# Weights in 8 KB rows, x loads without pauses, memory tiles moved behind fillers, and bias pieces beside a projection, in a hybrid attention layer

### What is the reference?

```python
def reference(x, mem, ...):                      # x (8, 2048, 1024), mem (8, 256, 1024), all float32
    h = _rmsnorm(x, pre_norm)
    parts = jnp.split(h @ w_in, split_at, axis=-1)   # w_in (1024, 11264)
    # A: three groups of 8 heads of 64, dilations 1, 4, 16: rotary on q and k, banded attention,
    #    group outputs combined by softmax of their log-sum-exps
    # B: 8 heads of 64, 8 x 16 neighbourhood on the 32 x 64 grid, with a bias per head
    out_b = neighbourhood(parts[9], parts[10], parts[11], na_rpb)
    # C: 4 heads of 128, cross-attention into 256 memory tokens
    k_m, v_m = jnp.split(_rmsnorm(mem, mem_norm) @ w_mem_kv, 2, axis=-1)
    # gates (silu) on each branch, three branch projections, sigmoid merge, one output projection
    y = sum(gates[:, :, b] * ((out[b] * silu(g[b])) @ w_branch[b]) for b in range(3))
    return x + _rmsnorm(y @ w_out, post_norm)
```

### What does the change do?

The host lays each weight block out as 128 rows of 8 KB, in the order in which the slot holds it; before, one load read 1 KB rows (2 KB rows for w_br and w_out) out of the matrix. The x loads no longer wait for weight loads, and the weight loads are allowed behind other x tiles. The q and k projections of the first window stand earlier in the list. The memory tiles are normalised and transposed three filler groups later. The gain of the memory norm is loaded with tile 15, where the mask and the first rotary table already were, instead of with tile 17. Each bias piece goes in one entry with the third projection of its block.

```diff
-    w_in = din("w_in", [D, NIN])
-    w_mem = din("w_mem", [D, 1024])
-    w_br = [din("w_br%d" % b, [512, D]) for b in range(3)]
-    w_out = din("w_out", [D, D])
+    w_in = din("w_in", [NIN // 256, 128, 2048])
+    w_mem = din("w_mem", [4, 128, 2048])
+    w_br = din("w_br", [6, 128, 2048])
+    w_out = din("w_out", [4, 128, 2048])
...
-        spec(name, w_in[:, c0:c0 + 256], 8)
+        spec(name, w_in[c0 // 256], 8)
...
-    todo += [(it, qk_group(0, 0, tb)) for tb, it in enumerate((10, 11, 14, 18))]
-    todo += [(it, qk_group(0, 1, tb)) for tb, it in enumerate((15, 16, 17, 19))]
+    todo += [(it, qk_group(0, 0, tb)) for tb, it in enumerate((8, 9, 13, 18))]
+    todo += [(it, qk_group(0, 1, tb)) for tb, it in enumerate((11, 12, 15, 19))]
     todo.sort(key=lambda e_: e_[0])
-    GATE = {3: 0, 9: 1, 13: 2}
-    P.allow(2, after=5)
-    P.allow(3, after=10)
-
-    def x_load(tt):
-        if tt in GATE:
-            P.add("xgate", w=P.weights(("A00v", "A00q", "A00k")[GATE[tt]]))
+    P.allow(2, after=3)
+    P.allow(3, after=7)
+    for tt in range(NX):
         P.add("xload", tt=tt)
-    for tt in range(NX):
-        x_load(tt)
...
-        if it == 15:
-            P.allow(5, after=15)
+        if it == 12:
+            P.allow(4, after=12)
         if it + NX < 18:
-            x_load(it + NX)
+            P.add("xload", tt=it + NX)
...
-    with_ = {0: [("xnorm", 16)], 1: [("xnorm", 17)], 2: [("xtrans", 16)], 3: [("xtrans", 17)]}
+    with_ = {3: [("xnorm", 16)], 4: [("xnorm", 17)], 5: [("xtrans", 16)], 6: [("xtrans", 17)]}
...
-        if n == 4:
-            P.allow(len(P.specs), after=15)
+        if n == 0:
+            P.allow(len(P.specs), after=17)
...
             if pair < 3:
-                dense.insert(2, lambda: bias_piece(pair + 1, b))
+                dense[2] = both(dense[2], lambda: bias_piece(pair + 1, b))
...
-                e.dma_start(out=ring[s][:, 0:nch * src.shape[1]].rearrange("p (c n) -> p c n", c=nch),
-                            in_=src.rearrange("(c p) n -> p c n", p=128)).then_inc(s_w[s], 16)
+                e.dma_start(out=ring[s][:, :], in_=src).then_inc(s_w[s], 16)
...
-                    e.dma_start(out=wbs[b], in_=w_br[b][:, 512:1024].rearrange("(c p) n -> p c n", p=128)
-                                ).then_inc(s_wb, 16)
+                    e.dma_start(out=wbs[b].rearrange("p c n -> p (c n)"), in_=w_br[2 * b + 1]).then_inc(s_wb, 16)
...
-                if tt == 17:
+                if tt == 15:
                     e.dma_start(out=gbm, in_=g_mem[:, :]).then_inc(c_sem["gmem"], 16)
-                if tt == 15:
...
-            elif kind == "xgate":
-                sp.wait_ge(s_w[a["w"]["slot"]], a["w"]["loaded"])
...
+def weight_blocks(w, cols):
+    w = np.asarray(w, dtype=np.float32)
+    k, n = w.shape
+    return np.ascontiguousarray(w.reshape(k // 128, 128, n // cols, cols).transpose(2, 1, 0, 3).reshape(n // cols, 128, -1))
```

More of the change, by code:

```diff
@@ L350, in build @@
     spec_in("B0q", OFF_B)
-    spec("KM0", w_mem[:, 0:256], 8)
-    spec("VM0", w_mem[:, 512:768], 8)
-    spec("VM1", w_mem[:, 768:1024], 8)
+    spec("KM0", w_mem[0], 8)
+    spec("VM0", w_mem[2], 8)
+    spec("VM1", w_mem[3], 8)
     spec_in("B0k", OFF_B + 512)
-    spec("KM1", w_mem[:, 256:512], 8)
+    spec("KM1", w_mem[1], 8)
     for hf in range(2):
@@ L371, in build @@
                 if nh == 0 and i == 0:
-                    spec("WB%d" % b, w_br[b][:, 0:512], 4)
+                    spec("WB%d" % b, w_br[2 * b], 4)
     for nh in range(2):
         for i in range(2):
-            spec("WO%d%d" % (nh, i), w_out[512 * i:512 * i + 512, 512 * nh:512 * nh + 512], 4)
+            spec("WO%d%d" % (nh, i), w_out[2 * nh + i], 4)
     P.allow(1)
@@ L900, in weights @@
             src, nch = P.specs[w["spec"]]
-            return ring[w["slot"]][:, 0:nch * src.shape[1]].rearrange("p (c n) -> p c n", c=nch)
+            return ring[w["slot"]][:, :].rearrange("p (c n) -> p c n", c=nch)
         def bank_empty(counts):
@@ L1560, in make_in_maps @@
     shared = dict(c)
[L1561 to L1566, removed]
+    shared["w_in"] = weight_blocks(w_in[0], 256)
+    shared["w_mem"] = weight_blocks(w_mem_kv[0], 256)
+    shared["w_br"] = np.concatenate([weight_blocks(w[0], 512) for w in (w_branch_a, w_branch_b, w_branch_c)])
+    shared["w_out"] = np.ascontiguousarray(np.stack([weight_blocks(np.asarray(w_out[0])[512 * i:512 * i + 512], 512)
+                                                     for i in range(2)], axis=1).reshape(4, 128, 2048))
     shared["g_pre"] = f(np.broadcast_to(np.asarray(pre_norm[0])[None, :], (128, D)))
```

### Where does the old version spend its time?

One profiled execution on the slowest core, in us unless ns is written; L12 is line 12 of the kernel. 1 busy time (PEld: TensorE's weight loads), 2 busy tenths in 40 slices (PEclk: granted clock), 3 DMA queues, 4 the chain that ended last, 5 costly groups with the idle time before them and its releaser, 6 DMA issues.

```text
span 1019.7 us, 17835 instructions; the slowest of 8 cores (1010.4 to 1019.7 us)
## 1 busy us (share of the span) xinstructions
PE 951.6 (93%) x6160; PEld 478.7 (47%) x6160; DVE 424.0 (42%) x635; ACT 487.5 (48%) x736; POOL 212.4 (21%) x190
## 2 busy tenths in 40 slices
PE   2786999999999999999999899999999999999996
PEld 2554646655556655534344333333444444444443
DVE  3523235555433554543434245454222222222376
ACT  4653674445565445565656456565222222222333
POOL 0020000000221011221112132424543353333100
PEclk9898999999999999999999999999999999999999
DMA  8794424434625155553422941526555054020295
GB/s 213 198 199 86 102 40 71 62 60 81 110 48 92 35 93 98 126 99 62 68 63 47 129 82 23 77 41 85 104 93 63 1 64 62 2 40 1 85 312 202
DMA packets 93655, 89.62 MB, mean 88 GB/s; under 512 B 16256, under 2 KB 79744, under 8 KB 92928
## 3 DMA queue, kind: packets, MB, share of 16 engines
q0 software_dynamic: 55200, 30.41, 24.1%
q1 hardware_dynamic: 38368, 58.07, 22.3%
HBM read 100.71 MB, written 8.55 MB: 107 GB/s over the span
## 4 chain that ended last, share of the span: by engine, by line
PE 81%; DMA 9%; DVE 3%; ACT 3%; issue 2%; SPq 1%; POOL 0%; DVEq 0%; ACTq 0%; POOLq 0%
PE psall L961 29%; PE psall L1055 16%; PE psall L939 9%; PE psall L1067 8%; PE psall L1081 5%; PE psall L988 4%; PE psall L1014 3%; DMA ring<-w_in 3%; PE psall L974 2%; PE psall L999 2%; DMA scr_f<-cB 2%; ACT pt L1155 2%; DMA arena<-arena 1%; DMA accd<-x 1%; PE psall L1023 1%
## 5 line engine op out<-in xcount | busy, mean ns | idle before, releaser
L961 PE MATMUL psall<-hT,ring 128*128 128x512 bf16 x1536 | 364.3, 385 | 0.0
L961 PEld LDWEIGHTS psall<-hT,ring 128*128 128x128 bf16 x1536 | 142.2, 99 | 175.6 <-issue 26.5
L1155 ACT ACTIVATE pt<-psall 128x1024 bf16<-128x1024 f32 (+3 forms) x176 | 167.8, 953 | 39.2 <-PE psall L974 21.8
L1055 PE MATMUL psall<-hT,ring 128*128 128x512 bf16 x768 | 181.4, 379 | 1.8 <-DVE arena L1246 1.8
L1184 ACT ACTIVATE arena<-psall,mb_sb 128x512 f32<-128x512 f32 x96 | 66.0, 687 | 178.7 <-PE psall L1055 178.7
L1305 DVE TENSOR_TENSOR arena<-psall,arena 128x512 f32<-128x512 f32 x96 | 66.4, 691 | 183.1 <-PE psall L1067 176.7
L939 PE MATMUL psall<-ring,hT 128*128 128x256 bf16 x1024 | 126.5, 280 | 12.7 <-DVE hT L1233 12.4
L1133 ACT ACTIVATE arena<-psall 128x512 bf16<-128x512 f32 x128 | 76.4, 597 | 115.9 <-PE psall L961 115.8
L939 PEld LDWEIGHTS psall<-ring,hT 128*128 128x128 bf16 x1024 | 106.1, 116 | 28.7 <-issue 17.7
L1055 PEld LDWEIGHTS psall<-hT,ring 128*128 128x128 bf16 x768 | 75.0, 98 | 92.6 <-issue 2.5
L1340 POOL DMA_DIRECT2D ring<-w_in x44 | 39.3, 896 | 353.3 <-PE psall L939 146.5
(11 more groups left out here) (90 smaller groups left out, 851.2 us busy)
## 6 DMA issues: line engine op xcount, KB each, us to landing
ring<-w_in POOLq DMA_DIRECT2D x44, 512.0 KB, 8.3
out<-hT SPq DMA_DIRECT2D x16, 512.0 KB, 4.4
arena<-arena SPq DMA_DIRECT2D x96, 64.0 KB, 2.6
accn<-x SPq DMA_DIRECT2D x8, 512.0 KB, 6.4
accd<-x SPq DMA_DIRECT2D x8, 512.0 KB, 6.3
accd<-scr_a SPq DMA_DIRECT2D x8, 512.0 KB, 5.9
arena<-scr_f SPq DMA_DIRECT2D x32, 128.0 KB, 3.3
arena<-scr_f SPq DMA_DIRECT2D x16, 256.0 KB, 5.3
```

Source lines behind the costliest of these rows:

```text
L961: m = e.matmul(o, lhsT=wv[:, c, col:col + 128], rhs=hT[:, c, j["tb"] * 512:(j["tb"] + 1) * 512], start=(c == 0), stop=(c == 7))
L1055: m = e.matmul(bank(b0), lhsT=wv[:, c, a["nc4"] % 2 * 128:a["nc4"] % 2 * 128 + 128], rhs=hT[:, c, sl], start=(c == 0), stop=(c == 7))
L1155: e.activation(out=ps[j["ip"]][:, :, lo:hi], in_=sv[:, :, lo:hi], func=AF.Exp, scale=sc_c if kind == "scoreC" else 0.125).then_inc(s_exp, 1)
```

### What were the times without the change?

| | before |
|---|---|
| time, median of 3 runs | 1017.78 us (1017.66 to 1020.63) |
| profiled execution, its own time | 1020.74 us |
| its span on the slowest core (core 3) | 1019.7 us |
| spans of the 8 cores | 1010.4 to 1019.7 us |
| TensorE matmul busy | 951.6 us (93%) |
| VectorE, ScalarE, GpSimd busy | 424.0, 487.5, 212.4 us |
| DMA packets, written | 93,655, 89.62 MB |
| of these on the weight queue | 55,200, 30.41 MB |

### What was predicted before the run?

TensorE, busy 951.6 of 1019.7 us, was taken as the bound, so only its idle time could shrink. 1017.8 less 12 for the start and 8 for the neighbourhood stage gave 998 us, range 988 to 1009.

### Faster or slower?

Run time went down by 1.2%.

The kernel after takes 1007.79 us (median of 4 runs; before 1019.2 us over 4 runs), 11.4 us less; the ratio of the times is 0.9879 with a 95% interval of 0.9857 to 0.9900, so 1.2% less. One of the four runs (1070.03 us) ran with one die at a lower clock, and such runs are in none of the ratios and intervals in this text.

A forecast was written before the change was run, and what follows sets the result against it.

The forecast's parts named there:

- the start up to the last token tile: Start, until x has arrived: shorter weight loads save some 5 us, dropped pauses a few more; counted as 6 us.
- The cut to 6 us: Start: savings on the arrival of x set at 6 us, since half of TensorE's idle time hangs on norms and evictions.
- the clock before the gather: Start, before the rotary gather: the forecast sum has no term for a change in granted clock there.
- The price of a weight block: Start, weight loads: a block with 8 KB rows takes 2 to 3 us of all DMA engines, instead of 4.4.
- the gap: Start, TensorE's 8.4 us wait for the first memory tile: moved projections and a shorter rope gather save 6 us.
- short waits would go and none would come: Neighbourhood stage (attention B): bias pieces beside projections remove TensorE's waits for exponentials, 14 waits of 11.9 us; 8 us saved.
- The way to the other side: Start and neighbourhood stage: late first weight block, delayed small transfers and moved waits give 1022 us; chance of slower 0.03.

### Why was the prediction right, and where it was not?

998 us was forecast in a range of 988 to 1009; 1007.8 us was measured. Direction and range hold, but of the 20 us forecast only 11.4 came.

**The main cause of the gain is the start up to the last token tile.** The forecast had 5 us there for shorter weight loads and a few more for the pauses that the loads of x no longer make, and cut the two to 6 us, since half of TensorE's idle time there was put down to norms and evictions. Measured, the rotary gather, which marks the end of that phase, starts at 62.7 instead of 72.6 us (means over 8 cores): 9.9 us. With the 8 KB rows alone it started at 67.6, with everything but the rows at 72.4, and with rows but with the pauses at 66.6. So rows bring 5.0 us, and doing without pauses another 3.9, but only once the rows are long. The cut to 6 us was the step that was mis-sized. With 1 KB rows and no pauses TensorE stood still for 6.5 and 6.0 us for weight blocks on core 2, and in the kernel after for none.

A second term was put at nothing: the clock before the gather. Up to the gather TensorE runs the same 316 matmuls in every kernel. Before, it was idle for 28.3 us and busy for 44.3; after, for 22.9 and 39.8 us (means over 8 cores). So 5.4 of the 9.9 us are shorter waits, and 4.5 are the same work done faster. The mean granted clock from 10 us to the gather rose from 0.905 to 0.984; by these shares alone 44.3 us would become 40.7, an estimate, so the clock accounts for most of the 4.5. On core 2, before and then after (us, busy time of TensorE and the other engines, granted clock, DMA share, GB/s):

```profile
10.00:54.60 44.60, 27.98 (x208) 20.49 (x207) 20.08 (x29) 26.54 (x50) 1.75 (x2) 0.89 0.81 192
10.00:54.60 44.60, 31.79 (x269) 22.95 (x272) 26.04 (x37) 32.52 (x64) 3.70 (x7) 1.00 0.92 270
```

What raises the clock was not tested alone. Less idle time is not all of it: with everything but the rows TensorE was idle for 31.6 us up to the gather, and the granted clock was 0.963.

The price of a weight block was forecast too low: 2 to 3 us of all 16 engines, measured 3.4 (4.4 before). It was reasoned from the other queue, which took 642 us of engine time for 12.36 MB, and from the half megabyte that a block writes (which gives 1.7 us, not the 1.6 of the forecast). But a block also reads 1 MB of float32. By the same rate an estimate for 1.05 MB is 3.4 us, which is what was measured; no run tests that the bytes read are what counts.

The Trainium skill (DMA: Bandwidth & Descriptors, section Queues, rings and completion order) says that each DMA engine takes the queues in turn, a packet at a time. The waits agree with that: a weight block in 1 KB rows comes in 1040 packets of about 500 bytes written (5.24 MB in 10400 for ten blocks) and falls behind beside x, whose rows are 4 KB, and in 8 KB rows, with 144 packets of 3.6 KB, it doesn't. The rows have a price for x, too: TensorE's first transpose of a token tile came at 10.2 us before and 10.1 us with everything but the rows, and at 13.3 us with the rows alone and 13.5 us after. The packets counted here are those of the profile, about one for each row; the page has several descriptors in a packet, and no run here shows the turns themselves.

**The step that failed in the start is the gap.** TensorE waits there for the first memory tile. The forecast was that with the memory tiles three projections further back, work would move into the 8.4 us of this gap, a shorter gather would take most of the rest and spare the low clock, and 6 us would be won. The three projections did move, but so did the end of the gap. The q and the k of the first window each go through a gather by DMA and a rotation on VectorE; in the new list the norms of the memory tiles stand behind both rotations on VectorE, and the second rotation waits for the second gather. The chain in the timeline of the kernel after, slowest core:

```profile
72.13 1.29 DVE L1248 TENSOR_TENSOR arena<-arena 128x512 f32<-128x512 bf16 x2 [12.30 <-DMA arena<-arena]
...
79.09 1.29 DVE L1248 TENSOR_TENSOR arena<-arena 128x512 f32<-128x512 bf16 x2 [4.86 <-DMA arena<-arena]
...
82.85 1.01 PE L916 MATMUL psall<-ident,pt 128*128 128x128 bf16 x8 [7.99 <-DVE pt L1221]
```

The first line is the first rotation, the second the one that had to wait for its gather, the third TensorE coming back. From gather to first score it is 25.4 us before and 25.7 after, with a granted clock of 0.85 in both. With the memory tiles put back alone, the first score came at 89.4 against 88.4 us. Where the second rotation came sooner, the gap did shrink: with everything but the rows it started 11.6 us behind the gather instead of 15.6, TensorE was idle for 4.2 us instead of 8.1, and the first score came 21.4 us behind the gather. Nor did the gather get faster in the kernel after: from its first issue to the first rotation it took 9.7 us before and 11.4 after (means over cores). Weight blocks load meanwhile in both; the DMA share in the first 5 us behind the issue was 1.25 before and 1.04 after, so it does not explain the difference.

**The step that failed in B is that short waits would go and none would come.** Beside a projection the bias piece, which has no matmul, no longer leaves TensorE waiting for an exponential; 8 us was forecast for this, and B became 4.0 us shorter (269.8 to 265.8). The small waits did go: 15.4 waits of the scores a core became 5.6. But one of 4.6 us (mean over cores, 3.4 to 6.5) stands in their place, where the longest was 1.4. In the timeline of the kernel after (slowest core):

```profile
555.24 0.53 POOL L1334 DMA_DIRECT2D ring<-w_in  x1 [4.70 <-PE psall L955]
557.52 1.73 SPq L1469 DMA_DIRECT2D arena<-scr_f  x2
565.58 1.26 POOL L1355 TENSOR_TENSOR accd<-arena 128x512 bf16<-128x512 f32 x1 [9.82 <-DMA arena<-scr_f]
566.93 0.60 ACT L1171 ACTIVATE arena<-psall 128x512 f32<-128x512 f32 x1 [6.26 <-POOL accd L1355]
567.42 1.02 ACT L1149 ACTIVATE pt<-psall 128x1024 bf16<-128x1024 f32 x1
568.59 0.61 PE L993 MATMUL psall<-arena 64*128 64x512 bf16 x2 [5.04 <-ACT pt L1149]
```

It is read from the bottom: the score waits for an exponential; that stands on ScalarE behind an eviction (L1171) that needs a denominator buffer; GpSimd has to free it and waits for denominators that come back from DRAM, 6.3 us after the end of their issue. The DMA share in the 10 us before:

```profile
550.00:555.00 5.00, 5.00 (x36) 2.00 (x34) 1.90 (x5) 3.10 (x6) 0.53 (x1) 1.00 1.05 182
555.00:560.00 5.00, 5.00 (x38) 2.81 (x34) 0.94 (x2) 3.41 (x5) 0.53 (x1) 1.00 1.02 185
```

At the end of the second pair weight slots come free one behind the other, and four blocks are loaded within 9 us, just as the denominators go out and back. When three of the later blocks were held back and issued one at a time, so that two loaded beside the round trip, it took 10.4 us instead of 15.5, the long wait was gone (the longest was 0.9 us) and B took 259.2 us, 10.6 less than before. Of these, the waits of the scores give 7.3 (10.7 to 3.4 us a core), close to the 8 us forecast; the rest goes with other waits and with the clock, which was granted at 0.996 in B before, 0.990 after and 1.000 here. So the short waits were worth about what was forecast; the burst beside them was overlooked. The bias pieces alone let the longest wait grow to 3.0 us; the 8 KB rows alone had none over 1.8, and there, as before, three blocks and not four load beside the round trip. So the burst of four comes with the shorter block. The kernel with the bias pieces alone could not be told from before in time (0.9991, 0.9961 to 1.0022).

**The way to the other side**, by which the kernel would take 1022 us, had three parts, and each was seen in part, though the sum put them at nothing. That x tiles issued at once would hold back the first weight block happens with 1 KB rows (first projection at 22.7 us for 16.4), and only the rows keep it off (17.8 us). That equal slots would move the waits elsewhere is the long wait of B. That long weight rows would delay the small denominator transfers is seen beside that burst: with the bias pieces moved, the longest wait was 3.0 and 3.4 us in the two kernels with 1 KB rows, and 4.6, 5.2 and 6.3 us in three with 8 KB rows and the burst, with round trips of 13.9 and 14.2 us against 15.5, 16.1 and 17.2 (means over cores). Why long rows do this was not tested.

What stays open: why the gathers landed sooner in the kernel with all but the rows, what raised the clock up to the gather, and the 1.4 us of A.

### What carries over to other kernels?

Here the cut of a transfer decided who waited when two queues shared the DMA engines. Make the rows of a critical load long before taking pauses away from its neighbour, and try both together: the rows alone gained half of the time up to the gather, and the rest of the change without the rows none of it. Price a load that casts by the bytes it reads as well; here that estimate fits, 3.4 us a block, where the bytes written gave 1.7. Where TensorE's waits are shortened, read the granted clock of the stretch beside them: here 4.5 of the 9.9 us up to the gather were the same matmuls in less time. Work moved into a gap pays only if what ends the gap stays where it was; look up which instruction stands ahead of the releaser on its own engine. After waits are smoothed away, look for bursts: here slots that came free close together started four loads within 9 us, and a round trip through DRAM beside them became the new longest wait.

### What did the runs show that was not expected?

- The eight times longer rows cut a weight load's DMA time only from 4.4 to 3.4 us of 16 engines. They also cut GpSimd's time for one issue, from 896 to 545 ns (39.3 to 23.9 us over 44 issues); what this is worth by itself was not tested.
- Holding back three weight loads of 512 KB each took 6.6 us off B, not far from the 8 us that the whole of the bias change was thought to bring.
